# Routing and expert blocks in one phase, with the first block's rows gathered by one-hot products

## The chip, the cores and the metric

One core of a Trainium2 chip. The metric is the device time of one execution in microseconds (us); lower is better. The kernel before takes 2108.09 us, the median of three runs (2107.69 to 2110.54).

## The reference

A backbone of two layers over 512 latent tokens (width 1024) and 256 context tokens. Layer 0 mixes tokens by retention, layer 1 by a grouped Fourier transform. Behind each mixer stands a mixture of 16 experts in 4 groups: a router scores each token, the best group is chosen by the sum of its two best experts, and the token goes to the two best experts of that group, weighted by their scores.

```python
scores = sigmoid(tokens @ router_w); sel = scores + router_bias
g_idx = argmax over groups of the sum of the two largest sel
experts = top 2 of sel in that group;  w = their scores / their sum
h = silu(xblk @ w_gate[e]) * (xblk @ w_up[e]);  y = h @ w_down[e]     # a block of 128 rows of one expert
x = x + gate * (w[0] * y[expert 0] + w[1] * y[expert 1])              # gate: one row of 1024, from c
```

The output is the RMS-normed latent stream after layer 1. All is float32. Context tokens pass through no expert that the output needs, so the kernel routes the 512 latent tokens alone.

## The kernel before

The program is a row of phases, each a block of five instruction streams (TensorE, VectorE, ScalarE, GpSimd, SyncE), written out by hand with semaphores; a barrier of all engines and a clearing of the semaphores stand between phases. An fp32 product is made of three products in fp32r (line 324 to 326, `three`), of a high part (ScalarE rounds it) and a low part (VectorE subtracts it) of each side.

- `project_residual` ends a mixer: output projection, residual, norm, modulation (`tok`, four tiles of 128 tokens), and the router's logits and scores (`sc`). SyncE's queue has nothing left to load near its end.
- `phase_route` loads three small constants (bias, order, below), then VectorE makes a chain of small steps, most of which wait for the one before (`step`): group choice, two experts per token as one-hot rows (`oh0`, `oh1`), their weights `wk`, and `both`. TensorE counts ranks and totals by triangular products (lines 1052 to 1058). VectorE makes the place of each token's two rows (`dest`, line 1133), then the table of blocks (line 1149). GpSimd scatters each token's row to its two places in `xs` in HBM by eight indirect DMAs (line 1041). Beside that SyncE loads the first six pairs of weight chunks of the first expert.
- `phase_experts` loops over blocks of 128 rows, 16 of them with these inputs (the loop has 23 turns, and those past the count do nothing). A block has 24 chunks (8 each for gate, up and down), each six products of 128x512 on TensorE. ScalarE and VectorE split chunk by chunk in pairs (lines 1313, 1373), into a ring of 12; SyncE reloads a pair's raw buffer when VectorE is through with it (line 1218). The first four gate chunks of a block come before its turn. The next block's rows (`xb`) are loaded by ScalarE's queue (line 1356), transposed by TensorE in halves (line 1242; the first after gate's last chunk, line 1283) and split. ScalarE copies the finished output from PSUM (line 1333) and stores it to `ys`.
- `phase_mix` (layer 0) and `phase_combine` (layer 1) gather each token's two output rows from `ys` by indirect DMA, weight and add them, multiply by `gate` (lines 1655, 1470) and add to the residual.

Of the kernel before, what the change touches and what calls it, by code (L numbers as in the profile page):

```python
# [25 lines left out]
P = 128  # L26
# [15 lines left out]
H = 512  # L42
# [761 lines left out]
def project_residual(nc, a, scr, tag, layer, kt, w_view, gT, x_src, res, tok, sc, ident, minus_half, rows=None, raw=None):  # L804
# [8 lines left out]
    with ExitStack() as ctx:  # L813
# [11 lines left out]
        gate_in, x_in = sem("gate_in"), sem("x_in")  # L825
# [5 lines left out]
        with nc.Block() as block:  # L831

            @block.sync
            def _(sp):
# [17 lines left out]
                sp.dma_start(rw[:], a["router_w"].rearrange("(k p) e -> p k e", p=P)).then_inc(rw_in, 16)  # L852

# [148 lines left out]
def phase_route(nc, a, scr, layer, tok, sc, dest, wk, table, raw):  # L1002

    with ExitStack() as ctx:
        sb, sem, banks = alloc(nc, ctx, f"route{layer}")
        bias, order = sb("bias", [P, NE]), sb("order", [P, NE + NG + MAX_OVER + 1])
        below = sb("below", [P, 2, P])  # L1010
        sel, oh0, oh1, tmp, both = (sb(n, [P, NX, NE]) for n in ("sel", "oh0", "oh1", "tmp", "both"))
        rank = sb("rank", [P, NX, NE])
        pair = sb("pair", [P, NX * NG, 6])
        gsum, gone, gkey = (sb(n, [P, NX, NG]) for n in ("gsum", "gone", "gkey"))
        mx, wf, df = sb("mx", [P, NX, 1]), sb("wf", [P, NX, 2]), sb("df", [P, NX, 2])
        cnt = sb("cnt", [P, 8, NE])
        cmp_ = sb("cmp", [P, MAX_OVER, NE])
        tf = sb("tf", [P, NBLK + 2])
        pL = banks("pL", 2)
        in_c = sem("consts_in")  # L1020
        chosen, ranked, placed, dv = sem("chosen"), sem("ranked"), sem("placed"), sem("dve_steps")
        sent, w_in = sem("rows_sent"), sem("weights_in")
        with nc.Block() as block:

            @block.sync
            def _(sp):
                sp.dma_start(bias[:], a["router_bias"].rearrange("(o e) -> o e", o=1).to_broadcast([P, NE])
                             ).then_inc(in_c, 16)
                sp.dma_start(order[:], a["order"].to_broadcast([P, NE + NG + MAX_OVER + 1])).then_inc(in_c, 16)
                sp.dma_start(below[:], a["below"].rearrange("s p c -> p s c")).then_inc(in_c, 16)  # L1030
                weights = expert_weights(a, layer)
                for c in range(RAW // 2):
                    sp.dma_start(raw[:, 2 * c:2 * c + 2], weights[c // (KT // 2)][0, :, c % (KT // 2)]).then_inc(w_in, 16)
                sp.wait_ge(w_in, 8 * RAW)

            @block.gpsimd
            def _(pool):
                pool.wait_ge(placed, 1)
                for t in range(NX):
                    for s in range(2):  # L1040
                        pool.indirect_dma_start(
                            out=scr["xs"], out_offset=bass.IndirectOffsetOnAxis(ap=dest[:, 0, s, t:t + 1].bitcast(U32), axis=0),
                            in_=tok[:, t], in_offset=None, bounds_check=(NBLK + 1) * P - 1, oob_is_err=False
                        ).then_inc(sent, 16)
                pool.wait_ge(sent, 16 * 2 * NX)

            @block.tensor
            def _(pe):
                pe.wait_ge(in_c, 48)

                pe.wait_ge(chosen, 1)
                for t in range(NX):
                    for u in range(t + 1):
                        last = pe.matmul(pL[0][:, t * NE:(t + 1) * NE], below[:, 0 if u == t else 1], both[:, u],
                                         start=u == 0, stop=u == t)
                for u in range(NX):
                    last = pe.matmul(pL[1][:, 0:NE], below[:, 1], both[:, u], start=u == 0, stop=u == NX - 1)
                last.then_inc(ranked, 1)

            @block.vector  # L1060
            def _(dve):
                own = Count(dv)

                def step(ins):
                    own.inc(ins)
                    own.after(dve)

                dve.wait_ge(in_c, 48)
                flat = [P, NX * NG, EPG]
                step(dve.tensor_tensor(sel[:], sc[:], bias[:].rearrange("p (o e) -> p o e", o=1).to_broadcast([P, NX, NE]),  # L1070
                                       ALU.add))

                s4 = sel[:].rearrange("p t (g e) -> p (t g) e", e=EPG)
                pairs = [(i, j) for i in range(EPG) for j in range(i + 1, EPG)]
                for n, (i, j) in enumerate(pairs):
                    own.inc(dve.tensor_tensor(pair[:, :, n:n + 1], s4[:, :, i:i + 1], s4[:, :, j:j + 1], ALU.add))
                own.after(dve)
                step(dve.tensor_reduce(gsum[:].rearrange("p t g -> p (t g)"), pair[:], AX.X, ALU.max))

                def first_largest(out, v, key, n, first):  # L1080

                    step(dve.tensor_reduce(mx[:].rearrange("p t o -> p (t o)"), v, AX.X, ALU.max))
                    step(dve.tensor_tensor(key, v, mx[:].to_broadcast([P, NX, n]), ALU.is_ge))
                    step(dve.tensor_tensor(key, key, first.rearrange("p (o e) -> p o e", o=1).to_broadcast([P, NX, n]),
                                           ALU.mult))
                    step(dve.tensor_reduce(mx[:].rearrange("p t o -> p (t o)"), key, AX.X, ALU.max))
                    step(dve.tensor_tensor(out, key, mx[:].to_broadcast([P, NX, n]), ALU.is_equal))

                first_largest(gone[:], gsum[:], gkey[:], NG, order[:, NE:NE + NG])

                step(dve.tensor_scalar(gkey[:], gone[:], BIG, -BIG, ALU.mult, ALU.add))
                step(dve.tensor_tensor(s4, s4, gkey[:].rearrange("p t (g o) -> p (t g) o", o=1).to_broadcast(flat), ALU.add))
                for s, oh in enumerate((oh0, oh1)):
                    first_largest(oh[:], sel[:], tmp[:], NE, order[:, 0:NE])
                    if s == 0:
                        step(dve.scalar_tensor_tensor(sel[:], oh[:], -2 * BIG, sel[:], ALU.mult, ALU.add))
                    step(dve.tensor_tensor(tmp[:], oh[:], sc[:], ALU.mult))
                    step(dve.tensor_reduce(wf[:, :, s], tmp[:], AX.X, ALU.add))
                dve.tensor_tensor(both[:], oh0[:], oh1[:], ALU.add).then_inc(chosen, 1)
                step(dve.tensor_tensor(mx[:], wf[:, :, 0:1], wf[:, :, 1:2], ALU.add))  # L1100
                step(dve.reciprocal(mx[:], mx[:]))
                step(dve.tensor_tensor(wk[:], wf[:], mx[:].to_broadcast([P, NX, 2]), ALU.mult))
                dve.wait_ge(ranked, 1)
                step(dve.tensor_copy(rank[:].rearrange("p t e -> p (t e)"), pL[0][:, 0:NX * NE]))

                total, more, end, other = (cnt[:, i] for i in range(4))
                step(dve.tensor_copy(total, pL[1][:, 0:NE]))
                step(dve.tensor_scalar(more, total, float(P), None, ALU.is_gt))
                for m in range(2, SEQ // P):
                    step(dve.scalar_tensor_tensor(more, total, float(m * P), more, ALU.is_gt, ALU.add))  # L1110

                step(dve.tensor_copy(end, more))
                src, dst = end, other
                for d in (1, 2, 4, 8):
                    own.inc(dve.tensor_copy(dst[:, 0:d], src[:, 0:d]))
                    step(dve.tensor_tensor(dst[:, d:], src[:, d:], src[:, 0:NE - d], ALU.add))
                    src, dst = dst, src
                end = src
                base, over = cnt[:, 4], cnt[:, 5]

                step(dve.tensor_scalar(base, order[:, 0:NE], -float(P), float(NE * P), ALU.mult, ALU.add))
                step(dve.tensor_tensor(over, end, more, ALU.subtract))
                step(dve.tensor_scalar(over, over, float(P), float(NE * P - P), ALU.mult, ALU.add))
                step(dve.tensor_tensor(over, over, base, ALU.subtract))
# [24 lines left out]
                step(dve.tensor_copy(table[:], tf[:]))  # L1149

RAW, RING = 12, 12
AHEAD = 4

# [638 lines left out]
```

## Time and profile before

| | before |
|---|---|
| median of three runs | 2108.09 us |
| profiled execution | 2110.89 us, span 2109.2 us |
| TensorE / VectorE / ScalarE / GpSimd busy | 1882.3 / 1523.9 / 1101.5 / 176.5 us |
| DMA | 601.92 MB, mean 285 GB/s |
| mean granted TensorE clock | 0.939 of full speed |

Times in the views are microseconds from the span's start. PE is TensorE, PEld its weight loads, DVE VectorE, ACT ScalarE, POOL GpSimd, SP SyncE; a name with q behind it is that engine's own queue of DMA issues. A product in full fp32 shows as two records. The bracket at the end of a row is the idle time ahead of it and what ended it. Matmul records overlap: their distance, not their duration, is the pace.

### The profile page before, as it was taken

Reading aid. Unit: us, or ns where it says so; the run is one execution under the profiler, and the core shown is the slowest. Engines: PE = TensorE matmul, PEld = TensorE weight load, DVE = VectorE, ACT = ScalarE, POOL = GpSimd, SP = SyncE. Lnnn points to the kernel's source line nnn. Section 1 sums busy time; section 2 is a strip of 40 time slices with the busy share of each in tenths; the row PEclk is TensorE's granted clock in tenths of the full one; section 3 lists DMA queues with packets and bytes.
Section 4 is the critical chain, followed back from the end, with each engine's and each line's share of the span. In section 5 each row is a group of like instructions: output and inputs, shape, how many; then the busy total and the mean of one; then the engine's idle time right before and its main releaser. Section 6 shows DMA issues by size and latency. Waiting matters only on the chain. (4 is left out here: it accounts for less than half of the span.)

```text
span 2109.2 us, 26397 instructions
## 1 busy us (share of the span) xinstructions
PE 1882.3 (89%) x8526; PEld 1528.6 (72%) x8526; DVE 1523.9 (72%) x1469; ACT 1101.5 (52%) x1048; POOL 176.5 (8%) x215
## 2 busy tenths in 40 slices
PE   6699999999789469999999999687499999999992
PEld 1478777787678458888888888576388888888882
DVE  4774857667333468888888988644598989898985
ACT  4322131222231167777777776432477777777772
POOL 0012223132300100000000000200100000000002
PEclk9699999999989589999999999787799999999996
DMA  9374665666362389999999996422699999999994
GB/s 360 103 247 120 227 185 169 211 195 217 100 259 62 145 317 393 393 397 384 402 386 403 380 401 279 170 82 100 268 386 403 384 405 382 401 385 398 390 367 159
DMA packets 138687, 601.92 MB, mean 285 GB/s; under 512 B 15711, under 2 KB 28167, under 8 KB 88348
## 3 DMA queue, kind: packets, MB, share of 16 engines
q1 hardware_dynamic: 114506, 518.08, 63.0%
q10 hardware_dynamic: 13540, 46.16, 5.6%
q0 software_dynamic: 10608, 37.28, 5.5%
q8 instruction: 17, 0.28, 0.1%
q14 instruction: 16, 0.13, 0.0%
HBM read 548.47 MB, written 52.99 MB: 285 GB/s over the span
## 5 line engine op out<-in xcount | busy, mean ns | idle before, releaser
L1373 DVE TENSOR_TENSOR moe_wl<-raw,moe_wh 128x2048 fp32r<-128x2048 f32 x388 | 871.5, 2288 | 123.5 <-ACT moe_wh L1313 120.6
L1313 ACT ACTIVATE moe_wh<-raw 128x2048 fp32r<-128x2048 f32 x388 | 718.0, 1910 | 44.6 <-PE moe_pg L326 22.7
L324 PE MATMUL heads_pj<-heads_wh,hTh 128*128 128x512 f32 (+1 forms) x512 | 197.9, 387 | 16.6 <-DVE heads_rt L733 9.8
L324 PE MATMUL moe_pg<-moe_wh,moe_xh 128*128 128x512 f32 x528 | 209.0, 396 | 1.9 <-DVE moe_xl L1379 1.9
L326 PE MATMUL moe_pg<-moe_wh,moe_xl 128*128 128x512 f32 x528 | 206.7, 391 | 0.0
L325 PE MATMUL moe_pg<-moe_wl,moe_xh 128*128 128x512 f32 x528 | 205.4, 389 | 0.0
L324 PE MATMUL moe_pu<-moe_wh,moe_xh 128*128 128x512 f32 x512 | 202.6, 396 | 0.0
L324 PE MATMUL moe_pd<-moe_wh,moe_hh 128*128 128x512 f32 x512 | 202.6, 396 | 0.0
L326 PE MATMUL moe_pd<-moe_wh,moe_hl 128*128 128x512 f32 x512 | 200.1, 391 | 0.0
L326 PE MATMUL moe_pu<-moe_wh,moe_xl 128*128 128x512 f32 x512 | 199.7, 390 | 0.0
L325 PE MATMUL moe_pu<-moe_wl,moe_xh 128*128 128x512 f32 x512 | 199.1, 389 | 0.0
L325 PE MATMUL moe_pd<-moe_wl,moe_hh 128*128 128x512 f32 x512 | 199.1, 389 | 0.0
L325 PE MATMUL heads_pj<-heads_wl,hTh 128*128 128x512 f32 (+1 forms) x512 | 194.0, 379 | 0.0
L326 PE MATMUL heads_pj<-heads_wh,hTl 128*128 128x512 f32 (+1 forms) x512 | 193.9, 379 | 0.0
L558 ACT ACTIVATE heads_wh<-head_raw 128x1024 fp32r<-128x1024 f32 x52 | 55.0, 1063 | 221.1 <-DMA head_raw<-in_ret_w_in_dram 221.1
L324 PEld LDWEIGHTS heads_pj<-heads_wh,hTh 128*128 128x128 f32 x512 | 97.0, 190 | 53.5 <-issue 16.5
L702 DVE SCALAR_TENSOR_TENSOR heads_macc<-head_raw,cT,heads_macc 128x512 f32<-128x512 f32 x140 | 112.2, 801 | 21.8 <-DMA head_raw<-in_w_mod_dram 17.6
L324 PEld LDWEIGHTS moe_pg<-moe_wh,moe_xh 128*128 128x128 f32 x528 | 99.5, 188 | 21.6 <-DVE moe_xl L1379 2.2
L326 PEld LDWEIGHTS moe_pg<-moe_wh,moe_xl 128*128 128x128 f32 x528 | 99.1, 188 | 21.4
L325 PEld LDWEIGHTS moe_pg<-moe_wl,moe_xh 128*128 128x128 f32 x528 | 99.3, 188 | 19.8
L326 PEld LDWEIGHTS moe_pd<-moe_wh,moe_hl 128*128 128x128 f32 x512 | 96.1, 188 | 20.7
L326 PEld LDWEIGHTS moe_pu<-moe_wh,moe_xl 128*128 128x128 f32 x512 | 96.1, 188 | 20.7
(282 smaller groups left out, 2787.1 us busy)
## 6 DMA issues: line engine op xcount, KB each, us to landing
raw<-in_moe_w_gate_dram SPq DMA_DIRECT2D x132, 1024.0 KB, 7.4
raw<-in_moe_w_up_dram SPq DMA_DIRECT2D x128, 1024.0 KB, 7.1
raw<-in_moe_w_down_dram SPq DMA_DIRECT2D x128, 1024.0 KB, 9.8
head_raw<-in_w_mod_dram SPq DMA_DIRECT2D x80, 512.0 KB, 4.6
moe_xb<-xs_scr ACTq DMA_DIRECT2D x36, 512.0 KB, 8.9
ys_scr<-moe_yb ACTq DMA_DIRECT2D x34, 512.0 KB, 8.3
head_raw<-in_ret_w_in_dram SPq DMA_DIRECT2D x32, 512.0 KB, 5.2
xs_scr<-heads_zero POOLq DMA_DIRECT2D x25, 512.0 KB, 7.2
```

Of the source, the lines that this page charges most:

```text
L324: pe.matmul(out, lhs[0], rhs[0], start=start, stop=False)
L325: pe.matmul(out, lhs[0], rhs[1], start=False, stop=False)
L326: return pe.matmul(out, lhs[1], rhs[0], start=False, stop=stop)
L558: act.activation(wh[:, cc], raw[:, slot], ACT.Copy).then_inc(hi, 1)
L702: ins = dve.scalar_tensor_tensor(macc[:, v % 2], raw[:, slot, k % 2], cT[:, k:k + 1], mbias[:] if k == 0 else macc[:, v % 2], ALU.mult, AL ...
L1313: act.activation(wh[:, c % RING:c % RING + 2], raw[:, c % RAW:c % RAW + 2], ACT.Copy).then_inc(hi, 1)
L1373: dve.tensor_tensor(wl[:, c % RING:c % RING + 2], raw[:, c % RAW:c % RAW + 2], f(wh[:, c % RING:c % RING + 2]), ALU.subtract).then_inc(lo, 1)
```

## The change

Routing and experts become one phase, `phase_moe`.

- The three constants are loaded once, at the end of layer 0's `project_residual`, on SyncE's queue, and kept for both layers.
- The weights of the chosen experts (`wk`) are made later. The ranks are made in fp32r by eight products; `more`, its running sum and the places take a shorter chain, with constants made by GpSimd. VectorE splits one pair of chunks before and one behind that chain.
- The first block's rows don't come from HBM: VectorE makes four one-hot tiles (`hot`: token by place), TensorE sums `hot` against `tok` in full fp32 (`pG`), ScalarE copies the sum (`x0`), and it is transposed. The scatter runs beside this; the second block's rows are loaded by GpSimd's queue behind it, into `tok`'s memory, and so is `gate`.
- The engines read the count of blocks from `table` when it is ready, later than before.
- VectorE multiplies a block's finished output by `gate` out of PSUM (`weigh`), where ScalarE copied it; ScalarE stores it two turns later. The two phases that read `ys` lose their gate, its load and its multiplication.

```diff
 project_residual, SyncE, layer 0
+                if rc is not None:
+                    sp.dma_start(rc[0][:], a["router_bias"].rearrange("(o e) -> o e", o=1).to_broadcast([P, NE])
...
 TensorE
+                pe.matmul(pI[:, 0:P], below[:, 1], below[:, 0], start=True, stop=True).then_inc(iota_done, 1)
...
+                pe.wait_ge(chosen, 1)
+                pe.matmul(pR[:, 0:NX * NE], low[:, 0], both[:].rearrange("p t e -> p (t e)"), start=True, stop=False)
+                for u in range(NX - 1):
...
+                last.then_inc(ranked, 1)
+
+                for half in range(2):
+                    for t in range(NX):
+                        pe.wait_ge(hot_ok, t + 1)
+                        last = pe.matmul(pG[half][:, :], hot[:, t], tok[:, t, half * H:(half + 1) * H],
+                                         start=t == 0, stop=t == NX - 1)
+                    last.then_inc(x0_sum, 1)
+                for half in range(2):
+                    pe.wait_ge(x0_ok, half + 1)
+                    for k in range(4):
+                        last = pe.transpose(xT[half][:, k * P:(k + 1) * P], paired(x0, 4 * half + k), ident[:])
+                    last.then_inc(x_t, 1)
+                pe.wait_ge(table_ok, 1)
+                bound = pe.value_load(table[0:1, NBLK + 1:NBLK + 2], min_val=NE, max_val=NBLK)
                 pe.wait_ge(x_lo, 1)
...
                         if i == GATE_END:
-                            pe.wait_ge(x_in, b * 16 + 32)
+                            pe.wait_ge(x_first, 16)
+                            pe.wait_ge(x_in, b * 16 + 16)
                             transpose_x(0)
...
 ScalarE
-                        if i == GATE_END + 4:
+                        if i == GATE_END + 6:
                             store(b)
                         if i == GATE_END + 8:
+                            act.wait_ge(sent, 16 * 2 * NX)
...
 GpSimd, behind the eight indirect DMAs
+                pool.wait_ge(sent, 16 * 2 * NX)
+                pool.wait_ge(x_t, 2)
+                pool.dma_start(xb, xs[1]).then_inc(x_first, 16)
+                pool.dma_start(gate, scr["mod"][layer, 0:1, 5 * D:6 * D].to_broadcast([P, D])).then_inc(gate_in, 16)
...
 VectorE
+                dve.tensor_tensor(both[:], oh[:, 0], oh[:, 1], ALU.add).then_inc(chosen, 1)
+                split_lo(0, 0)
+
+                dve.wait_ge(ranked, 1)
...
+                step(dve.tensor_tensor(prod[:], more[:].rearrange("p (o e) -> p o e", o=1).to_broadcast([P, NE, NE]), earlier[:],
+                                       ALU.mult))
+                step(dve.tensor_reduce(over[:], prod[:], AX.X, ALU.add))
...
+                dve.tensor_copy(dest[:, 0], df[:]).then_inc(placed, 1)
+                dve.wait_ge(iota_ok, 1)
+                for t in range(NX):
+                    own.inc(dve.tensor_scalar(hot[:, t], iota[:], df[:, 0, t:t + 1], None, ALU.is_equal))
+                own.after(dve)
+                for t in range(NX):
+                    dve.scalar_tensor_tensor(hot[:, t], iota[:], df[:, 1, t:t + 1], hot[:, t], ALU.is_equal, ALU.add
+                                             ).then_inc(hot_ok, 1)
+
+                split_lo(0, 2)
...
+                def weigh(b):
+                    dve.wait_ge(gate_in, 16)
+                    dve.wait_ge(used, b * NCH + RING + AHEAD)
+                    dve.wait_ge(y_out, b * 16 + 1)
+                    for half in range(2):
+                        cols = slice(half * H, (half + 1) * H)
+                        dve.tensor_tensor(yb[:, cols], pd[half][:, :], gate[:, cols], ALU.mult).then_inc(y_read, 1)
...
+                        if i == GATE_END + 4:
+                            weigh(b)
...
 phase_combine and phase_mix, VectorE
-                    step(dve.tensor_tensor(yg[:, 0, t], yg[:, 0, t], gate[:], ALU.mult))
...
-                    step(dve.tensor_tensor(y0[:, t], y0[:, t], gate[:], ALU.mult))
```

## Rows read from the trace of the kernel before

**Rows 1.** Busy time by engine in one expert block, from the table by stage:

```profile
core 0: us, PE busy (x) PEld busy (x) DVE busy (x) ACT busy (x) POOL busy (x), PEclk, DMA share, GB/s
793.85:829.05 35.20, 35.20 (x164) 29.38 (x163) 31.07 (x19) 26.76 (x21) 0.00 (x0) 1.00 0.95 391
```

**Rows 2.** Timeline of layer 0's routing: start, duration, engine, line, operation:

```profile
708.87 0.18 ACT L955 ACTIVATE scores<-out_acc 128x16 f32<-128x16 f32 x1 [3.23 <-PE out_acc L900]
709.88 0.33 SPq L1027 DMA_DIRECT2D route_bias<-in_router_bias_dram  x1
...
713.69 0.23 DVE L1070 TENSOR_TENSOR route_sel<-scores,route_bias 128x64 f32<-128x64 f32 x1 [15.26 <-DMA route_below<-in_below_dram]
...
720.30 0.23 DVE L1099 TENSOR_TENSOR route_both<-route_oh 128x64 f32<-128x64 f32 x1
...
720.67 4.42 PE L1054 MATMUL route_pL<-route_both,route_below 128*128 128x16 f32 x20 [11.83 <-DVE route_both L1099]
...
726.90 0.23 DVE L1104 COPY route_rank<-route_pL 128x64 f32<-128x64 f32 x1 [5.89 <-PE route_pL L1057]
...
732.18 0.17 DVE L1133 CAST dest<-route_df 128x8 int32<-128x8 f32 x1
...
733.25 1.13 POOL L1041 DMA_INDIRECT xs_scr<-tok,dest  x1 [37.40 <-DVE dest L1133]
...
742.36 0.97 POOL L1041 DMA_INDIRECT xs_scr<-tok,dest  x1 [0.30 <-issue]
```

**Rows 3.** Timeline of TensorE at the start of layer 0's experts:

```profile
753.13 3.65 PE L1259 MATMUL moe_pd<-moe_xb,ident 128*128 128x512 f32 x4 [26.34 <-DMA moe_xb<-xs_scr]
...
758.65 0.50 PE L324 MATMUL moe_pg<-moe_wh,moe_xh 128*128 128x512 f32 x1 [0.93 <-DVE moe_xl L1379]
...
769.68 0.63 PE L1242 MATMUL moe_pT<-ident,moe_xb 128*128 128x128 f32 x4
```

**Rows 4.** DMA issue at 711.2: count, size, us from issue to landing:

```profile
raw<-in_moe_w_gate_dram SPq DMA_DIRECT2D x1, 1024.0 KB, 5.6
```

**Rows 5.** Timeline of ScalarE and VectorE where a block's output is copied:

```profile
825.60 7.33 ACT L1313 ACTIVATE moe_wh<-raw 128x2048 fp32r<-128x2048 f32 x4 [0.75 <-PE moe_pd L326]
827.56 8.90 DVE L1373 TENSOR_TENSOR moe_wl<-raw,moe_wh 128x2048 fp32r<-128x2048 f32 x4 [0.36 <-ACT moe_wh L1313]
833.91 1.09 ACT L1333 ACTIVATE moe_yb<-moe_pd 128x512 f32<-128x512 f32 x2 [0.97 <-PE moe_pd L326]
...
837.66 6.87 DVE L1373 TENSOR_TENSOR moe_wl<-raw,moe_wh 128x2048 fp32r<-128x2048 f32 x3 [1.20 <-ACT moe_wh L1313]
```

**Rows 6.** Timeline of TensorE: one full-fp32 product at the full clock:

```profile
111.89 1.02 PE L476 MATMUL heads_pS<-heads_macc,heads_ones 128*1 128x512 f32 x2
```

**Rows 7.** Table by stage: loads in routing, the scatter, the start of the experts:

```profile
716.00:718.00 2.00, 0.00 (x0) 0.00 (x0) 1.73 (x9) 0.00 (x0) 0.00 (x0) 0.50 1.02 434
742.00:744.00 2.00, 0.00 (x0) 0.00 (x0) 0.00 (x0) 0.00 (x0) 1.02 (x2) 0.50 0.97 379
756.00:758.00 2.00, 1.72 (x10) 0.99 (x8) 0.73 (x2) 0.72 (x2) 0.00 (x0) 0.87 0.87 369
```

**Rows 8.** Loads of a block's rows from 740 to 800, from issue to landing:

```profile
DMA to landing us min/median/max: 3.3/5.3/9.1
```

**Rows 9.** VectorE's waits from 794 to 1286, 14 blocks: total, times, longest:

```profile
DVE moe_wl L1373 <- ACT moe_wh L1313: 37.9, 43, 1.2
```

**Rows 10.** The chain that ended last, in the combination; GpSimd's last gather and its landing:

```profile
2085.58 1.24 DVE combine_yg L1470
...
2095.41 1.29 DVE combine_yg L1468
...
2086.72 0.99 POOL L1428 DMA_INDIRECT combine_yg<-ys_scr,dest  x1 [0.30 <-issue]
...
combine_yg<-ys_scr,dest POOLq DMA_INDIRECT x1, 5.2
```

**Rows 11.** Timeline of ScalarE at the start of the mixing phase:

```profile
1345.96 0.72 ACT L1603 ACTIVATE mix_th<-mix_traw,mix_rs 128x512 fp32r<-128x512 f32 x1 [2.05 <-DMA mix_traw<-in_dft_seq_dram]
```

More of the change, by code:

```diff
@@ L998, in _ @@
                 norm(NX - 1)
[L1002 to L1124, printed above, removed]
-                wide = lambda v: v.rearrange("p (o e) -> p o e", o=1).to_broadcast([P, NX, NE])
-                step(dve.tensor_scalar(tmp[:], rank[:], float(P), None, ALU.is_ge))
-                step(dve.tensor_tensor(tmp[:], tmp[:], wide(over), ALU.mult))
-                step(dve.tensor_tensor(tmp[:], tmp[:], wide(base), ALU.add))
-                step(dve.tensor_tensor(rank[:], rank[:], tmp[:], ALU.add))
-                for s, oh in enumerate((oh0, oh1)):
-                    step(dve.tensor_tensor(tmp[:], oh[:], rank[:], ALU.mult))
-                    step(dve.tensor_reduce(df[:, :, s], tmp[:], AX.X, ALU.add))
-                dve.tensor_copy(dest[:, 0], df[:].rearrange("p t s -> p s t")).then_inc(placed, 1)
-                dve.wait_ge(placed, 1)
-                step(dve.tensor_scalar(df[:], df[:], float(P), None, ALU.add))
-                step(dve.tensor_copy(dest[:, 1], df[:].rearrange("p t s -> p s t")))
-                step(dve.tensor_scalar(tf[:, 0:NE], order[:, 0:NE], -1.0, float(NE), ALU.mult, ALU.add))
-                step(dve.tensor_tensor(cmp_[:], end.rearrange("p (o e) -> p o e", o=1).to_broadcast([P, MAX_OVER, NE]),
-                                       order[:, NE + NG:NE + NG + MAX_OVER].rearrange("p (b o) -> p b o", o=1
-                                                                                      ).to_broadcast([P, MAX_OVER, NE]),
-                                       ALU.is_le))
-                step(dve.tensor_reduce(tf[:, NE:NBLK], cmp_[:], AX.X, ALU.add))
-                step(dve.tensor_scalar(tf[:, NE:NBLK], tf[:, NE:NBLK], float(NE - 1), None, ALU.min))
-                step(dve.memset(tf[:, NBLK:NBLK + 1], 0.0))
-                step(dve.tensor_scalar(tf[:, NBLK + 1:], end[:, NE - 1:NE], float(NE), None, ALU.add))
-                step(dve.tensor_copy(table[:], tf[:]))
@@ L1181, in phase_experts @@
         wh, wl = sb("wh", [P, RING, D], F32R), sb("wl", [P, RING, D], F32R)
-        xb, hs, yb = sb("xb", [P, D]), sb("hs", [P, D]), sb("yb", [P, D])
+        xb, hs, yb, gate = (tok[:, t] for t in range(NX))
+        bias, order, below = rc
+        low, iota, hot = sb("low", [P, 2, P], F32R), sb("iota", [P, P]), sb("hot", [P, NX, P])
+        x0 = sb("x0", [P, D])
+        base, late, earlier = sb("base", [P, NE]), sb("late", [P, NE]), sb("earlier", [P, NE, NE])
+        sel, tmp, both = sb("sel", [P, NX, NE]), sb("tmp", [P, NX, NE]), sb("both", [P, NX, NE], F32R)
+        oh, pick = sb("oh", [P, 2, NX, NE]), sb("pick", [P, 2, NX, NE])
+        rank, past = sb("rank", [P, NX, NE]), sb("past", [P, NX, NE])
+        pair = sb("pair", [P, NX * NG, 6])
+        gsum, gone, gkey = (sb(n, [P, NX, NG]) for n in ("gsum", "gone", "gkey"))
+        mx, wf, df = sb("mx", [P, NX, 1]), sb("wf", [P, 2, NX]), sb("df", [P, 2, NX])
+        more, over, end, prod = sb("more", [P, NE]), sb("over", [P, NE]), sb("end", [P, NE]), sb("prod", [P, NE, NE])
+        cmp_ = sb("cmp", [P, MAX_OVER, NE])
+        tf = sb("tf", [P, NBLK + 2])
         xh, xl = sb("xh", [P, KT, P], F32R), sb("xl", [P, KT, P], F32R)
@@ L1211, in _ @@
             def _(sp):
-                bound = sp.value_load(table[0:1, NBLK + 1:NBLK + 2], min_val=NE, max_val=NBLK)
+                for c in range(RAW // 2):
+                    sp.dma_start(raw[:, 2 * c:2 * c + 2], weights[c // (KT // 2)][0, :, c % (KT // 2)]).then_inc(raw_in[c], 16)
                 def load(b, i, experts):
@@ L1225, in _ @@
                     load(0, i, (0, 1))
+                sp.wait_ge(table_ok, 1)
+                bound = sp.value_load(table[0:1, NBLK + 1:NBLK + 2], min_val=NE, max_val=NBLK)
                 def body(b):
@@ new lines, in _ @@
+                step(dve.tensor_tensor(sel[:], sc[:], wide(bias[:]), ALU.add))
+                s4 = sel[:].rearrange("p t (g e) -> p (t g) e", e=EPG)
+                pairs = [(i, j) for i in range(EPG) for j in range(i + 1, EPG)]
+                for n, (i, j) in enumerate(pairs):
+                    own.inc(dve.tensor_tensor(pair[:, :, n:n + 1], s4[:, :, i:i + 1], s4[:, :, j:j + 1], ALU.add))
+                own.after(dve)
+                step(dve.tensor_reduce(gsum[:].rearrange("p t g -> p (t g)"), pair[:], AX.X, ALU.max))
@@ new lines, in _ @@
+                own.inc(dve.tensor_tensor(rank[:], seen, wide(base[:]), ALU.add))
+                own.after(dve)
+                for m in range(2, SEQ // P):
+                    step(dve.scalar_tensor_tensor(more[:], total, float(m * P), more[:], ALU.is_gt, ALU.add))
+                step(dve.tensor_tensor(prod[:], more[:].rearrange("p (o e) -> p o e", o=1).to_broadcast([P, NE, NE]), earlier[:],
+                                       ALU.mult))
+                step(dve.tensor_reduce(over[:], prod[:], AX.X, ALU.add))
@@ new lines, in _ @@
+                own.inc(dve.tensor_tensor(end[:], over[:], more[:], ALU.add))
+                step(dve.scalar_tensor_tensor(over[:], over[:], float(P), late[:], ALU.mult, ALU.add))
+                step(dve.tensor_tensor(past[:], past[:], wide(over[:]), ALU.mult))
+                step(dve.tensor_tensor(rank[:], rank[:], past[:], ALU.add))
+                flat = rank[:].rearrange("p (o t) e -> p o (t e)", o=1).to_broadcast([P, 2, NX * NE])
+                step(dve.tensor_tensor(pick[:].rearrange("p s t e -> p s (t e)"), oh[:].rearrange("p s t e -> p s (t e)"), flat,
+                                       ALU.mult))
```

142 lines of the change are left out of this document (105 added, 37 removed).

## The prediction

> **What bounds the kernel now.** I read the page first, then the table by stage, then the timeline of the two places that the change touches. In an expert block TensorE is busy for 35.20 of 35.20 us, VectorE for 31.07 and ScalarE for 26.76, and the DMA engines are 0.95 busy at 391 GB/s [rows 1]: the reader sees a phase that TensorE sets, with VectorE and the weight stream close behind. So 32 blocks (16 in each layer) cost what their products cost, and what the change can win lies outside them: between the end of one phase and the first expert product, and in the two phases that read the experts' output. The first of these is the larger. The last router score ends at 708.87 + 0.18 = 709.05, the first instruction behind the barrier starts at 709.88 [rows 2], and the first expert product at 758.65 [rows 3]: 49.6 us with TensorE nearly idle, once in each layer (the second layer repeats it).
>
> **The change in that stage, step by step (first layer's clock, in us).**
>
> 1. Constants come early, in the phase before, behind that phase's last loads on SP's queue, where nothing waits for them. VectorE waited for them until 713.69; now it starts at 709.9. Minus 3.8.
> 2. The chain to the chosen experts runs from 713.69 to 720.30 + 0.23 = 720.53, 6.84 us. Four steps on 128x64 leave it (the weights, made later beside TensorE's work); one is 0.23 and a gap of 0.03 [rows 2], together 1.0. New end: 709.9 + 5.8 = 715.7.
> 3. Ranks: 14 products of two records each become 8. A record of the narrow products takes 4.42/20 = 0.22 [rows 2], so 8 take 1.8 if each is one record, 3.5 if two, and 0.9 at twice the clock. I take 1.8: 717.5.
> 4. VectorE now splits a weight pair while the ranks are made. The first load lands 5.6 after its issue [rows 4], so at 709.9 + 5.6 = 715.5; ScalarE's half takes 7.33/4 = 1.8, VectorE's 8.90/4 = 2.2 [rows 5]: VectorE is free at 719.6. This added wait holds the places, which are queued behind it, for 2.1.
> 5. The chain of places took from 726.90 to 732.18 + 0.17, 5.45 [rows 2]. By 0.17 for 16 columns and 0.23 for 64, a step on 256 is estimated at 0.43 and one on 128 at 0.29, each with a gap of 0.03. The new chain: three overlapped steps 0.5, two counts 0.4, two of 256 columns 0.9, four small ones 0.8, two of 128 columns 0.65, the conversion 0.2, sum 3.5. Places at 723.1. The scatter used to start 0.9 later at 733.25; it starts at 724.0.
> 6. One-hot columns: four comparisons on 128x128 and a first addition, about 0.25 each, 1.3: 724.4.
> 7. The gather replaces a trip through HBM: 8 products of 128x512 in full fp32, 16 records. At the low clock such a record costs 0.86 (3.65 for four, the last one's tail left out) [rows 3], at the full one 0.43 (two in 1.02, of which the last alone is 0.59) [rows 6]. So 6.9 or 13.7. In the stage before, TensorE was granted 0.50, that is 1.2 GHz, until such wide products had run from 753.13 to about 756.5 (0.87 as the mean from 756 to 758) [rows 3, 7]. I take four records low and twelve high, 8.6: 733.0.
> 8. Copy, transposes and the split of x: from the start of the transposes, 753.13 + 3.5, to the first product took 2.0 [rows 3], the same here: first expert product at 735.1 instead of 758.65, 23.5 earlier.
>
> **What is late next.** The second block's rows still come through the scatter, and TensorE asks for them after eight chunks, 769.68 - 758.65 = 11.0 behind its first product [rows 3]: at 746.1. Before, the scatter was finished before the phase began; now it runs beside the weight loads. Eight loads of 1 MiB (two more than before, since the pairs that were split early give up their slots) at 434 GB/s are 19.3 us, from about 711.1; the scatter's 4.2 MB at 379 GB/s are 11.1 [rows 7]. If both queues only share the same engines the last of it is through at 741.5, landed at about 742.5, where POOL's own issue (742.36 + 0.97 - 733.25 = 10.1 [rows 2], from 724.0) would allow 734 and a landing. Then POOL issues the second block's rows (1.0 as one of its issues) and they land 3.3, 5.3 or 9.1 later [rows 8]: at 746.8, 748.8 or 752.6. TensorE waits 0.7, 2.7 or 6.5. Loads run beside it, so I take the median, 2.7. The gate follows on the same queue by 1.3, so about 750.1; behind VectorE's wait for it stands the split of chunk 12, done 1.4 + 2.2 later at 753.7, and TensorE, delayed by 2.7, wants chunk 12 at 735.1 + 12 x 1.46 + 2.7 = 755.3. It is covered, by 1.6 only: with the 9.1 landing it isn't, but then TensorE waits for the rows as long. Net gain of the stage: 23.5 - 2.7 = 20.8 in each layer, 41.6 together.
>
> Whether that wait exists hangs on how queues share. By the Trainium skill (DMA: Bandwidth & Descriptors, Queues, rings and completion order) each engine goes round the queues that have work, a packet from one before it turns to the next. By that rule the scatter gets no precedence over the loads and the wait stands; no row of the stage before shows the two side by side, so the first rival keeps its chance.
>
> **The gate at the experts' output.** VectorE gets two multiplications of 128x512 per block, about 1.3 (as its other pair on that size), and ScalarE loses two copies, 1.09 [rows 5]. The new instruction waits for TensorE's last product of the block before; queued behind it are VectorE's splits, and ScalarE's store, now two turns later, waits for it, with ScalarE's splits behind that. VectorE reaches the place at 827.56 + 8.90 = 836.46; ScalarE, which had waited for the same event, went on at 833.91, so VectorE doesn't wait. Its next split starts at 837.66 after 1.20 idle [rows 5]; 1.3 fills just that hole. ScalarE's store waits until 837.7 and it has the pair after next ready 0.4 later than now; TensorE holds some ten chunks in the ring. VectorE idles 37.9/14 = 2.7 a block for ScalarE's splits [rows 9]. I cost it at nothing; without that cover it is 1.3 x 32 = 42. After the last block the two multiplications take the place of ScalarE's copies: 0.3 later per layer, minus 0.6.
>
> **The readers of the output.** In the final combination each of four tiles loses a multiplication of 1.24 on VectorE. The fourth tile began at 2095.41. Without the gate the first three end at 2095.41 - 3 x 1.24 = 2091.7, and its rows land 5.2 behind an issue at 2086.72, at 2091.9 [rows 10]: it starts 3.4 earlier and is itself 1.24 shorter, 4.6 (0 at least; 5.0 if the rows come earlier too, as the gate's half megabyte no longer loads ahead of them). In the mixing phase TensorE starts on the table of sequence cosines, for which ScalarE waited on a DMA until 1345.96 [rows 11], not on VectorE. There the multiplications win nothing by themselves, and the gate's load, which leaves the queue ahead, brings the table 0.5 MB / 400 GB/s = 1.3 earlier. I take 1.2 (0 to 1.3).
>
> **Sum.** 41.6 - 0.6 + 4.6 + 1.2 = 46.8. Against the profiled execution's 2110.89 (span 2109.2 and 1.7 around it) that is 2064.1; that execution lies 2.8 above the median of the runs, so against 2108.09 it is 2061.3.
>
> **Rivals.**
>
> - *The rows are on time.* The scatter is served ahead of the loads, lands near 738.5, and the second block's rows at 743 to 745. For it: POOL alone needs 10.1, and alone on the engines the scatter ran at 379 GB/s. Against it: both queues have work at once. Gain 23.5 a layer, 25.2 with the gather at full clock throughout: 2108.1 - 47.0 - 5.2 = 2055.9 down to 2052.5.
> - *The start is late.* The gather stays at 1.2 GHz (13.7, first product at 740.2, gain 18.4 less up to 1.4 of the wait), or the rows land after 9.1 (gain 17.0). For it: the clock stood at 0.50 in all the routing; against it: it rose within wide products before. 2 x 17.0 + 5.2 = 39.2: 2068.9. Two records for each rank product, 1.7, and reading the block count behind the table, up to 1.3 (a table load's length), add 6.0 over both layers: 2075, with some more for software descriptors made slowly beside VectorE: 2078.
> - *VectorE becomes the bound (the slower side).* The gate's wait ties VectorE to TensorE's last product and ScalarE to VectorE. Work is 31.1 + 1.3 = 32.4 of a 35.2 turn, so 2.8 of waiting is free. If none of today's 4.1 of VectorE's waits is absorbed, the turn is 1.3 longer, 42 over 32 blocks, and nearly all of the gain is gone: 2103. If VectorE also waits a further 1.0 a block for TensorE's product, as ScalarE does now, it is 32 more: 2135. It decides from 2.8 + 46.8/32 = 4.3 of waiting a block. Against it: the hole of 1.20 stands just where the new work falls, and ten chunks of lead cover the rest.
>
> **How the numbers follow.** Forecast 0.65, on time 0.17, late 0.13, VectorE 0.05. The range takes in the first three: 2050 to 2078. About 0.2%, 4.2 us, is what a measurement can tell from no change. Faster 0.95; the last rival splits into 0.02 same and 0.03 slower.
>
> **What would show it.** Steps 1 to 5: the conversion of places near 723 on this clock, 13.4 behind the last score. Step 7: sixteen records of 0.86 and 0.43, with the granted clock rising inside them. The floor: TensorE idle for some 3 us ahead of the transposes after the eighth chunk, released by a DMA of xs. The gate: VectorE near 32.4 busy a block with TensorE still at 35.2. The combination: four tiles 2.5 apart. I am wrong if TensorE shows idle time inside later blocks, if the stage from score to first product is longer than 33 us, or if that first wait is over 7.

## The result and the profile after

The changed kernel runs in 2104.58 us (median of 13 runs) against 2109.5 for the kernel before on the same chip: ratio 0.9974, 95% interval 0.9966 to 0.9982. It is faster by 4.9 us, a tenth of the 46.8 that were forecast (2061.3, range 2050 to 2078). The profiled execution took 2099.94, span 2098.1, and is the shortest of the 13, so the sums below, which go by the two spans, 2109.2 and 2098.1, have 11.1 us to account for and not 4.9.

The start of the experts came out as forecast in its sum. Timeline of the changed kernel in layer 0, as [rows 2, 3]:

```profile
707.19 0.18 ACT L961 ACTIVATE scores<-out_acc 128x16 f32<-128x16 f32 x1 [3.23 <-PE out_acc L906]
708.37 0.23 DVE L1314 TENSOR_TENSOR moe_sel<-scores,bias 128x64 f32<-128x64 f32 x1 [11.62 <-PEq L72]
714.39 0.23 DVE L1329 TENSOR_TENSOR moe_both<-moe_oh 128x64 fp32r<-128x64 f32 x1
715.05 2.29 DVE L1294 TENSOR_TENSOR moe_wl<-raw,moe_wh 128x2048 fp32r<-128x2048 f32 x1 [0.43 <-ACT moe_wh L1210]
720.51 0.17 DVE L1354 CAST dest<-moe_df 128x8 int32<-128x8 f32 x1
721.59 1.27 POOL L1273 DMA_INDIRECT xs_scr<-tok,dest  x1 [11.04 <-DVE dest L1354]
721.89 6.26 PE L1149 MATMUL moe_pT<-tok,moe_hot 128*128 128x512 f32 x8 [5.28 <-DVE moe_hot L1360]
727.99 3.60 PE L1149 MATMUL moe_pu<-tok,moe_hot 128*128 128x512 f32 x8
733.91 0.48 PE L324 MATMUL moe_pg<-moe_wh,moe_xh 128*128 128x512 f32 x1 [0.89 <-DVE moe_xl L1300]
```

From the last score to the first expert product it is 733.91 - 707.37 = 26.5 us, before 49.6; in layer 1 26.1 against 49.4. That is 46.4 won, with 47.0 forecast.

The loss is behind that product. Timeline of GpSimd, TensorE, VectorE and ScalarE in the first block of layer 0:

```profile
742.64 0.61 POOL L1279 DMA_DIRECT2D tok<-xs_scr  x1 [9.33 <-DMA xs_scr<-tok,dest]
743.25 0.56 POOL L1280 DMA_DIRECT2D tok<-mod_scr  x1
...
750.43 0.81 PE L1117 MATMUL moe_pT<-ident,tok 128*128 128x128 f32 x4 [4.29 <-DMA tok<-xs_scr]
754.44 1.29 DVE L1396 TENSOR_TENSOR tok<-moe_pd,tok 128x512 f32<-128x512 f32 x2 [7.61 <-DMA tok<-mod_scr]
...
756.37 1.92 ACT L1210 ACTIVATE moe_wh<-raw 128x2048 fp32r<-128x2048 f32 x1 [12.46 <-DVE tok L1396]
```

TensorE waits 4.29 for the second block's rows, VectorE 7.61 for the gate, and ScalarE 12.46 for VectorE. The table by stage around the wait (columns as [rows 1]):

```profile
744.00:746.00 2.00, 2.00 (x10) 1.38 (x8) 2.00 (x2) 0.00 (x0) 0.00 (x0) 1.00 0.98 381
...
750.90:753.90 3.00, 3.00 (x10) 2.44 (x9) 0.00 (x0) 0.00 (x0) 0.00 (x0) 0.51 0.98 392
```

The counts take in transposes and products that reach over an edge, so they don't give the pace. By their starts, products are 0.43 apart behind the wait (751.47, 751.90) and 0.23 ahead of it: the granted clock fell from 1.00 to 0.51, that is from 2.4 to 1.2 GHz.

And every later block is longer. The row of the transposes that each block has once (operation and tile, count; shortest, median and longest in ns; first and last start between 760 and 1300), of the changed kernel and then of the kernel before:

```profile
L1117 PE MATMUL moe_pT<-ident,tok x60: 272/281/283, 790.3 to 1287.2; 128*128 128x128 f32 x60
```

```profile
L1242 PE MATMUL moe_pT<-ident,moe_xb x64: 270/282/283, 769.7 to 1290.5; 128*128 128x128 f32 x64
```

The four transposes of a block start 0.12 apart, 0.36 from first to last, so a block lasts (1287.2 - 790.3 - 0.36)/14 = 35.47 us, before (1290.5 - 769.7 - 0.36)/15 = 34.70. Over the 144 products of a block, 0.77 is 5.3 ns each. The table by stage doesn't show it: it has TensorE busy for 35.20 of 35.20 and a clock of 1.00 in both kernels, as in [rows 1]:

```profile
839.51:874.71 35.20, 35.20 (x160) 28.78 (x159) 31.50 (x21) 25.13 (x18) 0.00 (x0) 1.00 0.96 387
```

The only trace there is the count of records in the same 35.20 us, x160 in place of x164.

The account, in us of the two spans (products' start times from the traces):

| part | forecast | measured |
|---|---|---|
| last score to first product, both layers | +47.0 | +46.4 |
| first chunks and first block, beyond later ones | -5.4 | -18.2 |
| the remaining length of all 32 blocks | 0 | -24.8 |
| last product to mixing, last product to end | +5.2 | +2.0 +4.3 |
| phases that the change leaves alone | 0 | +1.4 |
| sum | 46.8 | 11.1 |

The 18.2 are, over both layers, 8.7 of waiting for the second block's rows, 3.1 of products at 1.2 GHz behind that wait, 5.4 for the gate, and 1.0 of waiting for VectorE's split ahead of the fifth chunk.

### The profile page after: what moved, and what is told of

It reads as the page before. It is cut to its first block and busy times, and to the rows that moved or that the text cites. A ratio compares the mean times of both kernels' runs of the same rounds, so it can differ in the third digit from the quotient of the medians.

```text
span 2098.1 us, 26321 instructions
## 1 busy us (share of the span) xinstructions
PE 1924.5 (92%) x8522; PEld 1530.8 (73%) x8522; DVE 1556.4 (74%) x1515; ACT 1068.1 (51%) x988; POOL 183.9 (9%) x227
## 5 line engine op out<-in xcount | busy, mean ns | idle before, releaser
L325 PE MATMUL moe_pu<-moe_wl,moe_xh 128*128 128x512 f32 x512 | 203.7, 398 | 0.0
L324 PEld LDWEIGHTS moe_pu<-moe_wh,moe_xh 128*128 128x128 f32 x512 | 97.3, 190 | 22.1
```

Source lines behind the costliest of these rows:

```text
L324: pe.matmul(out, lhs[0], rhs[0], start=start, stop=False)
L325: pe.matmul(out, lhs[0], rhs[1], start=False, stop=False)
```

## Experiments: the longer blocks

Each expert product has two operands in on-chip memory: the moving one, 128x512 of the weight rings wh or wl, and the stationary one, the 128x128 tile of xh, xl, hh or hl that a PEld row loads ahead of it. Between the two kernels these tiles lie at other addresses. The first four runs moved them by unused bytes, in the changed kernel (first, third, fourth) and in the kernel before (second).

```
+        pad_x = sb("pad_x", [P, 8])
         xh, xl = sb("xh", [P, KT, P], F32R), sb("xl", [P, KT, P], F32R)
```

> The changed kernel with 32 unused bytes put ahead of the split token tiles xh, xl, hh, hl: in the changed kernel these stationary operands of the expert products start 32 bytes past a multiple of 64, here they start on a multiple of 64, as they did in the kernel before; the weight rings stay on a multiple of 64. Nothing else differs. Address theory: the expert products go back from 233.3 ns, start to start, to the 226.7 ns of the kernel before; 2328 products a layer x 6.6 ns x 2 layers is 30.7 us, so about 2074 against the changed kernel's 2104.6, and 0.983 of the kernel before. Rival (the multiplication by the gate that VectorE now does out of PSUM, or the mixed load of the engines, slows TensorE's products): the pace stays at 233.3 ns and the time at about 2104.

> The kernel before with 32 unused bytes put ahead of its xh, xl, hh, hl, so that they start 32 bytes past a multiple of 64, as in the changed kernel. Address theory: its expert products slow from 226.7 to 233.3 ns and the kernel becomes about 31 us longer, 2140. Rival (something that VectorE, ScalarE or the queues do in the changed kernel): no difference, 2109.

For the third and fourth the bytes stand ahead of the weight rings, in the fourth ahead of xh too:

```
+        pad_w = sb("pad_w", [P, 8])
         wh, wl = sb("wh", [P, RING, D], F32R), sb("wl", [P, RING, D], F32R)
```

> The changed kernel with 32 unused bytes ahead of the weight rings: the rings wh, wl (the moving operands) now start 32 bytes past a multiple of 64, and xh, xl, hh, hl (the stationary ones), pushed by the same 32 bytes, on a multiple of 64. It splits the address theory. If the stationary operand's own start decides: 226.7 ns and about 2074. If moving and stationary have to start alike within 64 bytes (in the projection of heads and in the mixing phase both start 32 past, at 227 ns): 233.3 ns and about 2104. If the moving operand's own start decides, slower than 233.3. If no address matters: 233.3 ns.

> The changed kernel with 32 unused bytes ahead of the weight rings and 32 more ahead of xh: moving and stationary operands of the expert products both start 32 bytes past a multiple of 64. If they have to start alike within 64 bytes: 226.7 ns and about 2074. If the stationary operand's own start decides, or no address matters: 233.3 ns and about 2104.

The second alone went the way of the address theory: 32 unused bytes made the kernel before 1.0% slower, with nothing else changed, 35.48 a block. (It came to 22.5 us and not 31, as the expectations price the loss at 6.6 ns a product, and it is 5.3 on average.) The others stayed at 35.46 to 35.50. So addresses decide, VectorE's new multiplication isn't needed for the loss, and neither a start at a multiple of 64 nor one alike by 64 is the rule. What was left was the remainder of the start addresses of moving and stationary operand by a larger number:

> The changed kernel with 96 unused bytes ahead of xh, xl, hh, hl. The first four runs leave one reading of the addresses: every phase at 226.7 ns has moving and stationary operand at the same remainder by 128 bytes (the experts before 64 and 64, the heads 96 and 96, the output projection 64 and 64, or 0 and 0 after the change), every expert phase at 233.3 ns at unlike ones (0 and 32, 0 and 64, 32 and 64, 32 and 96, 64 and 96). Here both are 0 by 128, but 128 and 0 by 256. Same remainder by 128 decides: 226.7 ns and about 2074. Same remainder by 256 or more decides, or no remainder: 233.3 ns and about 2104.

> The changed kernel with 224 unused bytes ahead of xh, xl, hh, hl: moving and stationary operands have the same remainder by 128 (0), by 256 (128) and by 512 bytes (384). Theory of the same remainder, by whichever of the three: 226.7 ns and about 2074. Rival (the start of the stationary tile itself, or something else in the changed kernel): 233.3 ns and about 2104.

> The kernel before with 32 unused bytes ahead of its weight rings, so that these and xh, xl, hh, hl all move by 32: both at remainder 96 by 128. Alone, the move of xh, xl, hh, hl by 32 cost 1.0%. Theory of the same remainder: 226.7 ns and no difference, 2109. Rival (it is the stationary tile's own start that has to be a multiple of 64): 233.3 ns and about 2132.

> The kernel before with 256 unused bytes ahead of xh, xl, hh, hl: moving and stationary operands at the same remainder by 256 (192 and 192) and at unlike ones by 512 (192 and 448). Same remainder by 256 is enough: 226.7 ns, 34.70 us a block and no difference to the kernel before. Same remainder by 512 is needed: 231 to 233.3 ns, 35.4 a block and 20 us longer, 2131.

(The same edit with 24, 56 and 64 words ahead of xh, and in the kernel before 8 words ahead of the rings.) The row of the transposes with 224 bytes, and that of the kernel before with 32 bytes ahead of xh alone and ahead of both:

```profile
L1118 PE MATMUL moe_pT<-ident,tok x60: 270/282/283, 790.4 to 1276.5; 128*128 128x128 f32 x60
```

```profile
L1243 PE MATMUL moe_pT<-ident,moe_xb x60: 272/282/283, 768.3 to 1265.4; 128*128 128x128 f32 x60
```

```profile
L1243 PE MATMUL moe_pT<-ident,moe_xb x64: 270/282/288, 771.6 to 1292.3; 128*128 128x128 f32 x64
```

They give 34.70, 35.48 and 34.69. All runs on addresses together, with the remainders of the two start addresses by 256 bytes:

| kernel | moving, stationary by 256 | block us | median | ratio to before (95%) |
|---|---|---|---|---|
| before | 192, 192 | 34.70 | 2109.5 | |
| changed | 128, 160 | 35.47 | 2104.58 | 0.9974 (0.9966 to 0.9982) |
| changed, +32 xh | 128, 192 | 35.50 | 2103.1 | 0.9964 (0.995 to 0.9978) |
| changed, +32 rings | 160, 192 | 35.46 | 2100.92 | 0.9963 (0.9948 to 0.9977) |
| changed, +32 both | 160, 224 | 35.50 | 2103.97 | 0.997 (0.9957 to 0.9982) |
| changed, +96 xh | 128, 0 | 35.35 | 2099.11 | 0.9944 (0.9927 to 0.996) |
| changed, +224 xh | 128, 128 | 34.70 | 2079.77 | 0.9853 (0.9837 to 0.987) |
| before, +32 xh | 192, 224 | 35.48 | 2132.91 | 1.0101 (1.0084 to 1.0118) |
| before, +32 both | 224, 224 | 34.70 | 2111.09 | 1.0001 (0.9991 to 1.001) |
| before, +256 xh | 192, 192 | 34.70 | 2111.12 | 0.9999 (0.9989 to 1.001) |

Like remainders by 256 give 34.70 in four kernels at three remainders, unlike ones 35.35 to 35.50 in six. By 128 isn't enough (+96), by 512 isn't needed (+256: 192 and 448). 224 bytes bring 24.8 us between two medians from different sets of runs, or 25.5 by the two ratios to the kernel before; 0.77 x 32 is 24.6.

One run asks where in a step (the three products that make one fp32 product) the time goes, with the 224 bytes kept ahead of xh:

```
         xh = sb("xh", [P, KT, P], F32R)
+        pad_l = sb("pad_l", [P, 8])
         xl = sb("xl", [P, KT, P], F32R)
```

> The changed kernel with the 224 unused bytes, and 32 more between xh and xl: the stationary tile xh is still alike by 256 with the weight rings (128 and 128), xl, hh and hl are unlike (160). Of the three products of a step (xh with wh, xh with wl, xl with wh) the first two have a like pair, the third an unlike one; in the down part all have unlike ones. Theory A, a product is slow by its own pair: in the gate and up parts the distance from the third product to the next is 233 ns and the others stay at 227. Theory B, a product is slow while the unlike tile of the next product is loaded beside it: the distance from the second to the third is 233 ns, the others 227. Either way the down part is at 233 throughout, and the time is 768 x 6.6 ns + 520 x 6.6 ns = 8.5 us a layer above the kernel with the 224 bytes: 2097. Theory C, the layout as a whole decides: all parts at 233 (2104) or all at 227 (2080).

2100.86, ratio 0.9949 (0.9933 to 0.9966), 35.46 a block. Mean distance in ns from the start of a product to the start of the next, in the up part (475 to 512 records each):

| kernel | after xh with wh | after xh with wl | after xl with wh |
|---|---|---|---|
| +224 | 228.2 | 226.8 | 227.7 |
| +224, xl apart | 232.6 | 237.5 | 228.9 |
| changed | 233.3 | 233.1 | 233.3 |

Most is lost while xl, the unlike tile, is loaded beside the product of xh with wl: 10.7 of 16.3 a step. The product with the unlike pair of its own loses 1.2, so theory A falls; but 4.4 are lost on the like pair ahead, which B doesn't say. One unlike tile of two costs as much as two, which fits the sum of theory C but not its even spread. That the loss lies in how TensorE reads its two operands is the reading that is left, argued from this and not shown; how it spreads over a step stays open.

By the Trainium skill (SBUF — State Buffer, Who interferes with whom) TensorE reads the moving operand and the weights through two independent ports. The runs here differ: with the moving tile where it was, the place of the stationary one changed the pace of the products by 2.2% of a block.

## Experiments: the first block, and the gate

Here the later weight loads wait until the scatter has landed, and the gate is loaded by ScalarE's queue into x0:

```
+        gate = x0[:]
...
 SyncE
+                sp.wait_ge(sent, 16 * 2 * NX)
                 for i in range(RAW - AHEAD, NCH, 2):
                     load(0, i, (0, 1))
...
 ScalarE, behind the first split of x
+                act.dma_start(gate, ...).then_inc(gate_in, 16)
...
 GpSimd
-                pool.dma_start(gate, ...).then_inc(gate_in, 16)
```

> The changed kernel with its two late arrivals in the first block moved, addresses as they were. SyncE issues the ninth and later pairs of weight chunks only when the scatter has landed, so that the scatter has the DMA engines to itself earlier; the gate goes into x0, which is free after the first transposes, on ScalarE's queue ahead of everything else of the phase there. Theory: the gap of 5.19 us ahead of the transposes of the second block's rows (released by their DMA) and that of 3.35 us ahead of the transposes of h (a chain from the multiplication that waited 7.61 for the gate) fall to about 1.0 each; 6 us a layer, about 2092.5. The pace stays at 233.3 ns. Rival (the weights are late in place of the rows, since all of it shares the same DMA engines): the gaps move to the products behind, and the time stays at 2104.

2094.9, ratio 0.9921 (0.9904 to 0.9937). The gap of the gate is gone: the chunk with the transposes of h, 2.26 longer than in later blocks in the changed kernel, is no longer than there. The wait for rows is not: its chunk is 3.23 and 5.66 longer than in later blocks in the two layers, against 4.57 and 4.14. The scatter did land sooner, 6.8 behind the end of its last issue in place of 9.3, and GpSimd issued the load of the rows 6.2 and 7.2 behind the first product, in the changed kernel 8.7 and 8.9. But that load then took 8.5 and 9.5, there 7.7 and 6.5; the weight loads held back are issued at the same event (742.52 in layer 0). The next run adds like addresses and moves the transposes three chunks later:

```
-                        if i == GATE_END:
+                        if i == UP_MID - 1:
                             pe.wait_ge(x_first, 16)
```

> The 224 unused bytes (moving and stationary operands alike by 512), the scatter ahead of the ninth and later pairs of weight chunks and the gate on ScalarE's queue into x0, all three as tried before, and the transposes of the next block's rows three chunks later in every block, behind the third product pair of the up matrix. Theory: the first block, 43.6 to 46.2 us with the 224 bytes alone against 34.7 for every later one, loses the 2.3 to 2.7 of the late gate, and its wait for rows (3.2 to 5.7 us in the run with the scatter ahead) is covered by the 4.1 us that three chunks last; 8.5 to 10 us a layer off 2079.8: 2060 to 2063. Rival (the transposes are late for the split of the next x in the later place, or the weights behind the scatter are late): every later block shows idle TensorE, or the gaps move on in the first, and the time is 2070 or more.

> As the run with all of it, but without holding back the weight loads for the scatter: gate early into x0, transposes three chunks later, 224 bytes. It prices the order of scatter and loads. Theory: the rows land about as late as in the changed kernel (TensorE waited 4.6 to 7.2 for them), of which the three chunks cover 4.1; 0.5 to 3 a layer are left: 2063 to 2068. Rival (holding back loads costs as much as it brings): no difference between the two.

(The second of the two is the same without the wait on SyncE.) With loads held back 2070.64, ratio 0.9809 (0.9792 to 0.9825); without 2065.38, 0.9777 (0.9755 to 0.98), the lowest median of all, some 40 us under the changed kernel. The two intervals overlap, so the times alone don't part them; in the traces the first block takes 41.3 and 41.4 with the hold and 38.3 and 40.3 without, later ones 34.70 in both. With the hold the three chunks cover the rows, and the weights are late instead, as its rival said. Timeline of ScalarE and TensorE in that run:

```profile
745.96 1.92 ACT L1213 ACTIVATE moe_wh<-raw 128x2048 fp32r<-128x2048 f32 x1 [2.55 <-DMA raw<-in_moe_w_up_dram]
750.20 1.92 ACT L1213 ACTIVATE moe_wh<-raw 128x2048 fp32r<-128x2048 f32 x1 [2.31 <-DMA raw<-in_moe_w_up_dram]
...
764.35 1.58 PE L1189 MATMUL moe_pT<-ident,tok 128*128 128x128 f32 x8 [2.68 <-DVE tok L1414]
```

Without the hold the first block is 3.6 and 5.6 over a later one. Of this 1.3 and 0.8 go to a wait for VectorE's split ahead of the fifth chunk, the rest to the wait for rows and, in layer 1, the slow products behind it. The wait for rows in layer 0:

```profile
755.86 0.74 PE L1119 MATMUL moe_pT<-ident,tok 128*128 128x128 f32 x4 [1.89 <-DMA tok<-xs_scr]
```

Two chunks later still:

> The fastest kernel so far (224 bytes, gate early into x0, transposes behind the third product pair of the up matrix, loads not held back), with the transposes two chunks later still, behind the fifth. There 2.2 and 3.1 us of waiting for rows were left, and 1.6 of slow products behind the second. If the landing of the rows is all that is left in the first block, two chunks cover 2.7 us and 2 to 5 us more of both layers go: 2061 to 2063. If the later place ties ScalarE's split of the next rows to TensorE, every later block is longer than 34.70 and the time is 2070 or more.

2096.62, ratio 0.9931 (0.9915 to 0.9948): not the gain that was hoped for but the second case of the expectation. The first block shrinks in layer 1 to 1.5 over the later ones, but each later one is 35.86, with like addresses. ScalarE now waits for the transposes to split the next rows, and the transposes of h come late for it in every block:

```profile
899.71 0.60 ACT L1216 ACTIVATE moe_xh<-moe_pT 128x512 fp32r<-128x512 f32 x1 [3.57 <-PE moe_pT L1119]
...
907.30 1.34 PE L1188 MATMUL moe_pT<-ident,tok 128*128 128x128 f32 x8 [0.78 <-DVE tok L1413]
```

Of the three places tried, the one behind the third pair is the latest that costs later blocks nothing. Last, the gate alone undone, on the kernel with 224 bytes (the parts of the diff on the gate, reversed):

> The changed kernel with the 224 unused bytes, and the part with the gate undone: ScalarE copies a block's output out of PSUM, the gate is loaded and multiplied in the mixing phase and in the final combination, as in the kernel before. It prices that part alone against the kernel with the 224 bytes, 2079.8. As predicted (readers gain 4.6 and 1.2, the tail loses 0.6, blocks cost nothing): 5.2 longer, 2085. Theory from the traces (the same, but in the changed kernel the gate lands late in the first block and costs 2.7 a layer there): the loss of 5.2 and the gain of 5.4 cancel, 2080. Rival (the multiplication by the gate slows the later blocks): shorter than 2075, with later blocks under 34.70.

2082.62, ratio 0.9864 (0.9848 to 0.988), 2.9 longer than with it, or 2.3 by the ratios. That lies between the two expectations of 2085 and 2080, and the interval takes in both. The stretches of the traces tell more: last product to mixing +1.9, last product to the end +4.1, later blocks 34.70 in both, and the gap of 2.3 and 2.1 ahead of the transposes of h gone. The wait for rows was 7.6 and 6.5 here and 3.8 and 7.2 there. It varies between executions: in the seven kernels that differ from the changed one by unused bytes at most, the first block is 8.7 to 12.2 over later ones.

## Why the prediction was wrong, step by step

- **TensorE's blocks, priced at nothing: the step that failed.** "What the change can win lies outside them" took the length of a block as given by its products alone (34.70 us; the 35.20 of [rows 1], which the prediction also calls a turn, is the length of the stretch that was asked for). The change moved stationary and moving tiles to unlike remainders, which costs 0.77 a block, 24.6. No term of the sum stood for where tiles lie, and the blocks stood in it at nothing. The rival of a slower block named VectorE and a decision point of 4.3 us of waiting a block; VectorE was not the cause, as the kernel before slows the same way by 32 bytes.
- **Steps 1 to 8** hold in their sum, in part by luck: 26.05 from last score to first product was forecast, 26.5 measured. The prediction gives places 13.4 behind the last score, but its own steps come to 14.05 (723.1 - 709.05); 13.3 was measured (720.51 + 0.17 - 707.37). The chain to the chosen experts was 0.6 longer than worked out, and the split held the places for 0.7 and not 2.1 (ranks done at 716.61, VectorE free at 717.34). The gather took 9.7 against 8.6, as six of its records ran at the low clock and not four. There was no wait at the early constants.
- **The second block's rows, mis-sized.** 2.7 forecast, 4.6 and 4.1 measured, with 1.6 of products at 1.2 GHz behind them, which no term had. The load of the rows took 7.7 where the median 5.3 of [rows 8] was taken, and the scatter landed 1.3 later against the first product. The eight pieces landed 9.4 after their issue (median; before, alone, 4.3):

```profile
xs_scr<-tok,dest POOLq DMA_INDIRECT x8, 9.4
```

  By the rule cited from the Trainium skill (DMA: Bandwidth & Descriptors, Queues, rings and completion order) the scatter has no precedence over the loads; the trace agrees, with these 9.4 us.
- **The gate's wait, taken as covered.** The prediction followed the split of chunk 12 on VectorE, with 1.6 to spare. The gate came at 754.4, 20.5 behind the first product, not 15.0; and ScalarE's store, which stands ahead of all its later splits, kept it waiting for 12.46. The prediction names that chain for later blocks and doesn't price it in the first. It cost 2.7 in each layer.
- **The gate in later blocks costs nothing:** right, 34.70 with and without it at like addresses.
- **The readers of the output:** 4.6 less 0.3 was forecast for the end, 4.3 measured; 1.2 less 0.3 for the mixing, 2.0 measured. In the mixing the prediction had the multiplications win nothing by themselves; after the change ScalarE's first split of the table waits for GpSimd's `mix_rs` (0.98, at 1341.24) and no longer for the table, so the earlier table isn't the whole of it. At the end the chain that ended last no longer goes through the additions but through GpSimd's gather and its landing, the bound that the prediction had set at 2091.9 on the old clock:

```profile
2077.72 6.19 DMA combine_yg<-ys_scr,dest
```

The sign of the forecast was right. Like addresses alone bring the time to 2079.77 (0.9853, or 2078.5 on the 2109.5 above), the upper end of the range and not its middle: the first block stayed 8.7 or more over the later ones as long as its gate and rows came as in the changed kernel.

## What to carry to other kernels

When a change adds, drops or moves tiles, compare the start addresses of each product's two operands in both kernels (here by their remainder by 256 bytes) before anything else is priced. Take the pace of products from the distance of a row that comes once a block, as a busy share of 100% hides it. A load that is new to a phase's start needs its own term for each engine that queues behind its wait, not for the first alone. And where a scatter and loads share the DMA engines, try to move the place at which the result is wanted before holding loads back: here the first cost later blocks nothing, and the second made the weights late.

## What the runs showed of the hardware

Full-width products (128x128 by 128x512, fp32r) ran 2.2% slower (35.47 against 34.70 us for 144 and their transposes) when moving and stationary tile began at unlike remainders by 256 bytes, in multiples of 32; 32 unused bytes cost the kernel before 22.5 us (2132.91 against 2110.42). Where the two remainders were alike, 128, 192 or 224, the block took 34.70. Behind TensorE's wait of 4.29 us the granted clock was 0.51 for the next 3 us; behind one of 2.87 (the fastest kernel, layer 1) it was 0.61 on average from 1484.8 to 1487.8, and behind one of 3.50 (+224, layer 0) 1.00 from 750.7 to 753.7, so the length of that wait alone doesn't tell. The eight pieces of the scatter landed a median 9.4 us after their issue beside the weight loads, 4.3 alone.
